# A DeltaNet layer on eight cores: the projections of a tile ranked over four chunks instead of three

### What does this kernel compute?

```python
proj = rms_norm(h, norm1_w[l]) @ w_in[l]
dq, dk, dv, dz, da, db, fq, fk, fv = jnp.split(proj, IN_SPLITS, axis=-1)
qkv = jax.nn.silu(causal_dwconv(jnp.concatenate([dq, dk, dv], axis=-1), dn_conv_w[l]))
cq, ck, cv = jnp.split(qkv, (DN_QK, 2 * DN_QK), axis=-1)
q_a, k_a = l2_norm(cq...), l2_norm(ck...)          # 4 heads of 128
g_a    = -exp(dn_a_log) * softplus(da + dn_dt_bias);  beta_a = sigmoid(db)
# S_t = exp(g_t) (I - beta_t k_t k_t^T) S_{t-1} + beta_t k_t v_t^T ;  o_t = S_t^T q_t / sqrt(dk)
o_a = gated_delta_rule(q_a, k_a, v_a, g_a, beta_a)
o_a = rms_norm(o_a, dn_norm_w[l]) * silu(dz)
```

### What was edited?

A tile's chains get ranks from 4·tile − 4.7 on, in equal steps. The steps now add up to 4.0 where they added up to 3.0. With 16 chains a step is 0.25 instead of 0.1875, with 8 chains 0.5 instead of 0.375. All steps of a chain (matmul, eviction, taps, silu, norm) hang on that rank. The work, the buffers and every dependency stay.

```diff
         chains = tile_chains(tt)
         for i, cc in enumerate(chains):
-            at = 4 * tt - 4.7 + 3.0 * i / len(chains)
+            at = 4 * tt - 4.7 + 4.0 * i / len(chains)
```

### What does the profiler show before the change?

The page is one execution under the profiler, slowest core; times in us unless marked ns, Lnnn a source line. Parts: engine busy times, 40 slices in busy tenths (PEclk is TensorE's granted clock), DMA queues, the critical chain, the costliest instruction groups (busy, mean ns, idle before and its releaser), DMA issues.

```text
span 2027.7 us, 41094 instructions; the slowest of 8 cores (2012.2 to 2027.7 us)
## 1 busy us (share of the span) xinstructions
PE 1752.1 (86%) x10572; PEld 964.7 (48%) x10572; DVE 1449.1 (71%) x2650; ACT 1405.7 (69%) x2478; POOL 363.6 (18%) x533
## 2 busy tenths in 40 slices
PE   3687887788878888798988888888897999999998
PEld 2456656556655667644432222222233555555554
DVE  3887887778778686523468888878746888697676
ACT  4877778687878786565679999999834444363343
POOL 2431332333424245210020000011001100010000
PEclk9778788899999988699989999999998999999999
DMA  8411010101010004052281000011079931242221
GB/s 196 61 66 64 2 64 12 53 2 64 2 53 1 23 1 76 11 134 82 63 127 23 1 1 1 1 38 17 11 184 238 190 101 63 94 110 74 88 90 53
DMA packets 67487, 128.42 MB, mean 63 GB/s; under 512 B 26306, under 2 KB 38594, under 8 KB 65220
## 3 DMA queue, kind: packets, MB, share of 16 engines
q1 hardware_dynamic: 42324, 86.43, 14.4%
q0 software_dynamic: 24944, 39.37, 11.1%
HBM read 110.57 MB, written 34.60 MB: 72 GB/s over the span
## 4 chain that ended last, share of the span: by engine, by line
PE 54%; DVE 14%; ACT 13%; issue 12%; DMA 4%; POOL 1%; SPq 1%; DVEq 1%; ACTq 0%; POOLq 0%
PE upps L1226 11%; PE downps L1238 7%; PE pO L1156 6%; PE projps L856 6%; ACT PT L1502 4%; PE slot L1135 4%; PE dfps L1074 3%; DVE acc L1625 3%; PE coreps L958 3%; PE coreps L972 2%; DVE PaP L1803 2%; PE dfv L1095 2%; DVE uacc L1865 1%; DMA xr<-xl 1%; DMA turn_in<-kTd 1%
## 5 line engine op out<-in xcount | busy, mean ns | idle before, releaser
L1502 ACT ACTIVATE PT<-slot 128x1024 bf16<-128x1024 f32 x368 | 343.7, 1051 | 8.3 <-PE slot L1135 5.1
L1554 ACT ACTIVATE uacc<-upps,pp_s 128x384 f32<-128x384 f32 (+1 forms) x264 | 165.2, 637 | 235.2 <-PE upps L1226 225.3
L1865 DVE SCALAR_TENSOR_TENSOR uacc<-upps,pp_s,uacc 128x384 f32<-128x384 f32 (+1 forms) x528 | 270.5, 569 | 21.0 <-ACT uacc L1554 20.8
L1156 PE MATMUL pO<-PT,Vd 128*128 128x512 bf16 (+3 forms) x832 | 243.3, 375 | 20.9 <-DVE raw L1815 19.6
L856 PE MATMUL projps<-xnT,wbuf 128*128 128x512 bf16 (+2 forms) x832 | 225.0, 422 | 4.4 <-ACT rsb L1340 1.6
L1625 DVE SCALAR_TENSOR_TENSOR acc<-stg,pp_s,acc 128x512 f32<-128x512 f32 (+1 forms) x252 | 217.4, 870 | 8.5 <-DVE acc L1625 0.5
L1803 DVE TENSOR_TENSOR PaP<-PaP,PT 128x1024 bf16<-128x1024 bf16 x240 | 175.5, 731 | 21.3 <-ACT PT L1502 2.0
L1135 PE MATMUL slot<-qTd,kTd 64*128 64x512 bf16 (+3 forms) x832 | 159.2, 375 | 26.2 <-ACT PT L1502 24.2
L1238 PE MATMUL downps<-Wd,act 128*128 128x512 bf16 x704 | 157.0, 384 | 3.7 <-DVE act L1875 3.4
L1226 PE MATMUL upps<-hnT,wup 128*128 128x386 bf16 (+1 forms) x1056 | 155.7, 309 | 2.1 <-DVE uacc L1865 2.1
L1135 PEld LDWEIGHTS slot<-qTd,kTd 64*128 64x128 bf16 x832 | 47.2, 93 | 198.6 <-issue 197.1
(11 more groups left out here) (243 smaller groups left out, 3311.1 us busy)
## 6 DMA issues: line engine op xcount, KB each, us to landing
out<-ht SPq DMA_DIRECT2D x48, 512.0 KB, 5.0
ht<-out SPq DMA_DIRECT2D x32, 512.0 KB, 4.0
xt<-xl SPq DMA_DIRECT2D x21, 512.0 KB, 4.0
xs<-xnT SPq DMA_DIRECT2D x8, 1024.0 KB, 3.9
wbuf<-w_in POOLq DMA_DIRECT2D x56, 128.0 KB, 3.9
xr<-xl SPq DMA_DIRECT2D x13, 512.0 KB, 5.6
Wd<-w_down POOLq DMA_DIRECT2D x22, 256.0 KB, 13.4
wup<-w_up POOLq DMA_DIRECT2D x16, 352.0 KB, 35.2
```

Source lines behind the costliest of these rows:

```text
L1156: ins = P.matmul(pO[:, m * 512 + off:(m + 1) * 512], lhsT=Vd[:, kb * 512 + hp * 128:kb * 512 + (hp + 1) * 128], rhs=PT[p % NPT][:, m * 512 ...
L1502: A.activation(out=PT[p % NPT][:], in_=slot(("S", p))[:], func=AF.Exp, scale=0.125).then_inc(at_act.sem, 1)
L1554: A.activation(out=uacc[n % 3][w][:, 0:N], in_=up_ps[(2 * n + w) % 6][:, 2:N + 2], func=AF.Identity, scale=pp[:, wc + 2:wc + 3], bias=pp[: ...
L1865: V.scalar_tensor_tensor(out=uacc[n % 3][w][:, 0:N], in0=up_ps[(2 * n + w) % 6][:, j:j + N], scalar=pp[:, wc + j:wc + j + 1], in1=uacc[n % ...
```

### How fast was the old version?

| | us |
|---|---|
| median of 3 runs | 2033.83 (2032.46 to 2036.39) |
| the profiled execution, its own time | 2029.28 |
| span of its slowest core | 2027.7 (cores 2012.2 to 2027.7) |
| TensorE matmul busy, of the span | 1752.1 (86%) |
| VectorE busy | 1449.1 (71%) |
| ScalarE busy | 1405.7 (69%) |
| GpSimd busy | 363.6 (18%) |

### What was expected?

In the DeltaNet stage, the first 860 us, no engine was taken to be alone at its limit. Gains of 5 and 4 us less 3 to 6 lost made about 3 us faster: 2030 us, range 2014 to 2048.

### Faster or slower?

Change in run time: +0.57%.

The change made the kernel slower: 2045.38 us (median of 8 runs, 2040.56 to 2048.64) against 2033.76 us before (median of 8), a ratio of 1.0057 with a 95% interval of 1.0043 to 1.0070. Executions in which one die ran at a lower clock are left out of this ratio and of all that follow.

What follows compares the result with a forecast made beforehand.

Steps and rivals of the forecast that it cites:

- the price of the table loads: DeltaNet stage, ScalarE: silus thinner among exponentials, eight more loads at 1.283 us, 10 us of ScalarE, perhaps 3 on the path.
- only the order moves: DeltaNet stage: no work added or removed except ScalarE's table loads; projections stretch over part of the 33 us pause.
- The gain of the order: DeltaNet stage: 0 to 1.5 us on each of five full tiles, about 5 us after the last projection.
- the later input of the next tile: Tile borders: next input transposed only after the last projection, about one chunk later in rank, shrinking the 33 us reserve.
- The strongest way to a slower result: Late keys stall chunks about 3 us at each of seven tile borders, plus more table loads: 2050 us; slower 0.35.
- the scatter of re-ordering: Whole kernel: chance variation in time from re-ordering, put at 10 us, with the forecast gain inside it.
- VectorE would be evened out: DeltaNet stage: stretched projections and earlier chunks level VectorE; little won, as TensorE is equally busy on both sides of the pause.

### Why was the prediction wrong?

The kernel was forecast 3 us faster and became 11.6 us slower. The cause is ScalarE's table loads. The later ranks tore a tile's silus into six more groups between exponentials, which is 12 loads of 1.283 us more, 15.4 us of ScalarE, and in the new order the loads cost more. The DeltaNet stage (up to the attention's first projection, mean of the eight cores) ended at 848.2 us before and at 863.2 us after. With every silu replaced by a copy of the same size, so that no such load is left in either kernel and nothing else moves, it ended at 832.3 us in the order of before and at 830.0 us in the changed order. So the loads are worth 15.9 us in the one order and 33.2 us in the other, 17.3 us more, while the order without them is not slower. With only six lone silus of the changed kernel replaced by copies, 12 loads fewer, the kernel took 1.0012 times the time before (0.9987 to 1.0036) and the stage ended 10.7 us earlier than with the change.

Point by point:

- The step that failed is the price of the table loads: eight more "would be 10 us of ScalarE, perhaps 3 of them on the path". That thinner silus mean more loads, and that this costs time, was right; the size was not. Twelve loads came, and the loads cost the stage 17.3 us more, where the sum had 3. The forecast gives no row for the 3, and ScalarE's busy time (38 to 43 of 51 us) says nothing of the places where the loads fall. The price belongs to the place: taking 12 loads of lone silus out of the changed kernel gave back 10.7 us of the stage; taking out 12 others, of silus that the change had torn apart just the same, gave back 3.4 us, and the time stayed at 1.0056 times that before; 12 taken from the kernel before gave 4.6 us.
- That nothing is added except table loads and only the order moves holds: 2490 instructions of ScalarE against 2478, and no other count changed.
- The gain of the order was put at about 4 us on five tiles and 5 us at the end, less up to 3 us for the later input of the next tile. It was of the right sign; without loads it is 2.3 us by the end of the stage, 4.5 us by the mean span of the cores (2006.7 to 2002.2 us) and some 7.7 us by time, from only two executions. How far it fell short is open. The end did shorten, from 79.5 to 70.4 us after the last projection, but the projections of tile 7 took 16 us longer (first to last matmul, mean of the cores, 76.7 to 92.5 us; without loads 75.4 to 88.5).
- The strongest way to a slower result, late keys of the next tile with stalls of 3 us at each tile border and more table loads, named 2050 us and so came near the time; it gave the stalls the larger part. Had stalls at the borders been the cause by themselves, the changed order would have stayed slower without loads.
- The range of 2014 to 2048 us holds the measured time only by its width, which was put for the scatter of re-ordering.
- That VectorE would be evened out came in small part: on core 5, around tile 6, it was busy 84% of the projections and 64% of the pause behind them, and after the change 81% and 71%. VectorE's busy time in the stage rose from 638.1 to 644.0 us (mean of the cores), but it was 644.2 us with the 12 loads taken away too, so that is not where the time went.

What stays open: 4.3 us of the stage (852.5 against 848.2) remain at the same count of loads. Without loads they are not there, so the places of the other loads are likely, but no run took these apart. What makes one place dear and another cheap was followed at a single place, and is not shown.

The Trainium skill, page "ScalarE: Activation LUTs", section "Table sets: the hidden batching unit", says to batch activations by table set. The runs agree on the direction, and add that a batch saved may be worth anything from 0.6 to 1.8 us (3.4 and 10.7 us for six batches). The same page of the Trainium skill, section "What ACT_TABLE_LOAD costs", puts a switch at 2.66 us, a load of 1283 ns and a drain of 1380 ns. The load agrees (1283 ns in every group); the drain is not in this trace: a load began at 403.19 us and its silu at 404.49, 1.30 us later.

### What carries over to other kernels?

Spreading work evenly over an order breaks up groups that share a state, here ScalarE's table: count the switches that the new order makes before counting what levelling may win. Then price a switch by its place and not by the engine's busy share: here 12 loads gave back as little as 3.4 us of the stage when taken away, and cost as much as 13.8 us when put in, 90% of their own length. That the dear ones stand ahead of steps that another engine waits for is likely, but was seen at one place only. Swapping a function for a copy of the same size, in the same order, isolates such a cost without moving anything else.

### What did the runs show of the hardware?

Taking 98 table loads (126 us of ScalarE at 1.283 us) out of the kernel before shortened its stage by only 15.9 us, while putting 12 in lengthened it by 13.8: the cost is far from linear. A delay on ScalarE can also go with a lower clock of TensorE: where two loads of 2.6 us delayed the chunks of tile 4, TensorE's granted clock in the following 16 us was 0.79 on core 5, against 1.00 where they were taken away, and a projection there took 3.62 us instead of 1.89. That the delay lowered the clock is not shown: another run that kept these two loads had 0.79 to 0.97 there on its cores.
